# Activation tables loaded by hand, a gated branch in two steps, another bank order, spread transposes and paired attention scores in a two-layer decoder trunk

### Which function is being tuned?

```python
for l in range(2):
    h = x @ w_in[l]                   # q | k | v | gu | gv | sb | sc | sh
    attn = swa_attend(q, k, v)        # exp(q k / 8 + bias) @ v / sum, window 128, 8 heads on 2 kv heads
    gm   = gu * (tril(W_s) @ layer_norm(gv) + b_s)            # chunks of 128 positions
    scv  = sb * causal_dwconv(sc * sh)
    gates = sigmoid(x @ w_gate[l] + b_gate[l])                # three gates
    merged = gates[0] * (attn @ p_attn) + gates[1] * (gm @ p_gmlp) + gates[2] * (scv @ p_conv)
    x = layer_norm(ALPHA * x + merged @ w_o[l])
    a, g = split(causal_dwconv(x @ w_up[l]) + b)
    x = layer_norm(ALPHA * x + (silu(g) * a) @ w_down[l])
```

### What does the change do?

- ScalarE's table sets are loaded by an instruction of the kernel's own (`table`), when the set differs from the one before. A square root becomes exp(-0.5 ln(v + eps)) on ScalarE, in the same set as the exponentials, and the reciprocals on VectorE go.
- The layer norm of gv is a step `gv` (matmul, statistics) and a later step `gvn` (scaling); `gm` comes later too.
- `take` gives a bank left over by a pair only to steps of the sample tokens, and drops it once the turn has passed.
- The transposes of the later tiles stand between the first columns of the mixer and of the feed-forward part. The state transposes `fsts` of group 0 come one column later, and the last two of a half in the down stage.
- Attention's two scores of a key block (both kv heads) go to a pair of banks. One exponential and one multiplication 1024 wide take them: 124 pairs in all.

```diff
@@ -244,7 +246,7 @@
 
 
     def take(self, s, n, freed):
-        if n == 1 and self.bank_hole is not None:
+        if s[-1] == "S" and self.bank_hole is not None:
             b = self.bank_hole
             self.bank_hole = None
         else:
@@ -252,6 +254,8 @@
             if n == 2 and b % 2:
                 self.bank_hole = b
                 b = (b + 1) % 8
+            elif n == 2 and self.bank_hole in (b, b + 1):
+                self.bank_hole = None
             self.bank_next = (b + n) % 8
         before = []
         for i in range(n):
@@ -286,28 +290,34 @@
         o, T, P = [], self.tiles(g), self.pts(g)
         T2, P2 = self.rest(g)
         o += [("tr", g, l, 0, t) for t in T[:4]]
-        o += [("fm", g, l, "q", c, "A") for c in range(4)] + [("fm", g, l, "k", 0, "A")]
-        o += [("tr", g, l, 0, t) for t in T2]
+        o += [("tr", g, l, 0, t) for t in T2[:-3]]
+        o += [("fm", g, l, "q", 0, "A"), ("fm", g, l, "q", 1, "A"), ("tr", g, l, 0, T2[-3])]
+        o += [("fm", g, l, "q", 2, "A"), ("fm", g, l, "q", 3, "A"), ("tr", g, l, 0, T2[-2])]
+        o += [("fm", g, l, "k", 0, "A"), ("tr", g, l, 0, T2[-1])]
         for p in P2:
             o += [("fm", g, l, "q", c, p) for c in range(4)] + [("fm", g, l, "k", 0, p)]
         if g == 0:
             o += [("sldld", g, l)]
         o += [("kv", g, l, t) for t in T]
         if (g, l) == (0, 0):
-            o += [("gpst", 0, 0), ("gpst_s", 0, 0)]
+            o += [("tabE",), ("gpst", 0, 0), ("gpst_s", 0, 0)]
         cols = [("gu", c) for c in range(4)] + [("sb", c) for c in range(4)]
         pr = []
+        gm = [("gm", g, l, t) for t in T]
         for n, (nm, c) in enumerate(cols):
-            if n == 7:
-                pr.append([("gv", g, l, T[-1]), ("gm", g, l, T[-1] - 2)])
+            gv = {7: T[7:-1] + [T[-1]]}.get(n, [])
+            for t in gv:
+                pr.append([("gvn", g, l, t - 1), ("gv", g, l, t)])
             pr.append([("fm", g, l, nm, c, p) for p in P])
-            if n < len(T) - 1:
-                pr.append([("gv", g, l, n)] + ([("gm", g, l, n - 2)] if n >= 2 else []))
+            if n > 0:
+                pr[-1] = [("gvn", g, l, n - 1 if n < 7 else T[-1])] + pr[-1]
+            if n >= 4:
+                pr[-1] += gm[2 * (n - 4):2 * (n - 4) + 2] if n < 7 else gm[6:7]
+            if n < 7:
+                pr.append([("gv", g, l, n)])
             if n == 3 and g == 0:
                 pr.append([("sck", g, l)])
-        pr[-1] += [("gm", g, l, T[-1] - 1)]
-        pr.append([("ucin", g, l)] + ([("ucin_s", g, l)] if g == 0 else []))
-        pr.append([("gm", g, l, T[-1])])
+        pr.append([("ucin", g, l)] + ([("ucin_s", g, l)] if g == 0 else []) + gm[7:])
         for c in range(4):
             pr.append([("fm", g, l, "sc", c, p) for p in P])
             pr.append([("fm", g, l, "sh", c, p) for p in P] + [("cv", g, l, c, p) for p in P])
@@ -372,15 +382,16 @@
             o += [("sffn", g, l, 6 * hf), ("sffl", g, l, 6 * hf + 2)]
         if hf == 0:
             o += [("tr", g, l, 1, t) for t in T[:4]]
-            for p in ["A"] + P2:
+            o += [("tr", g, l, 1, t) for t in T2[:-3]]
+            o += col(J[0], "a", "A") + col(J[0], "g", "A") + [("tr", g, l, 1, T2[-3])]
+            o += col(J[1], "a", "A") + [("tr", g, l, 1, T2[-2])]
+            o += col(J[1], "g", "A") + [("tr", g, l, 1, T2[-1])]
+            o += self.glu(g, l, J[0], "A")
+            for p in P2:
                 for j in J[:2]:
                     for w in ("a", "g"):
                         o += col(j, w, p)
-                    if p != "A" and j == J[1]:
-                        o += self.glu(g, l, J[0], p)
-                if p == "A":
-                    o += self.glu(g, l, J[0], p)
-                    o += [("tr", g, l, 1, t) for t in T2]
+                o += self.glu(g, l, J[0], p)
             late = [(J[1], "A")] + [(J[1], p) for p in P2]
         else:
             for w in ("a", "g"):
@@ -409,23 +420,24 @@
             if hf == 0:
                 o += [("xadd", g, l, 0, t) for t in ([n - 2] if n < 8 else T[6:])]
             if g == 0 and n % 2 == 1:
-                o += [("fsts", g, l, 6 * hf + n // 2)]
+                states = [("fsts", g, l, 6 * hf + n // 2)]
         if g == 0:
             o += [("sffn", g, l, 6 * hf + 5)] + ([("sffl", g, l, 7)] if hf == 0 else [])
         for p in ["A"] + P2:
             o += col(J[9], "a", p)
+            o, states = o + states, []
             for jj, pp in late:
                 o += self.glu(g, l, jj, pp)
             o += col(J[9], "g", p) + col(J[10], "a", p) + self.glu(g, l, J[9], p) + col(J[10], "g", p)
             late = [(J[10], p)]
-            if p == "S":
-                o += [("fsts", g, l, 6 * hf + 4), ("fsts", g, l, 6 * hf + 5)]
         self_late = sum([self.glu(g, l, jj, pp) for jj, pp in late], [])
         return o, self_late
 
     def steps_down(self, g, l, hf, late):
         o, T = [], self.tiles(g)
         o += [("dn", g, l, hf, 0, 0)] + late + [("dn", g, l, hf, 1, 0)]
+        if g == 0:
+            o += [("fsts", g, l, 6 * hf + 4), ("fsts", g, l, 6 * hf + 5)]
         prev = None
         for t in T:
             o += [("dn", g, l, hf, t, 1 if t < 2 else 2)]
@@ -697,11 +709,11 @@
             elif k == "as":
                 _, g, l, t = s
                 for ci in ([1] if self.first_p(g) and t == 0 else [0, 1]):
+                    u = s + (ci,)
+                    b, before = self.take(u, 2, ("act_exp", u))
+                    for w in before:
+                        e.wait_ge(*w)
                     for gI in range(2):
-                        u = s + (gI, ci)
-                        b, before = self.take(u, 1, ("act_exp", u))
-                        for w in before:
-                            e.wait_ge(*w)
                         for v in self.over(("fm", g, l, "q", 3), t * 128, 128) + self.over(("fm", g, l, "k", 0), t * 128, 128):
                             e.wait_ge(*sg("act_fm").at(v))
                         lo, hi = gI * 64, gI * 64 + 64
@@ -712,15 +724,16 @@
                             kt = self.kcar[lo:hi, l, :]
                         else:
                             kt = self.kT[lo:hi, (t - 1) * 128:t * 128]
-                        e.matmul(ps[:, b, :], lhsT=kt, rhs=self.ar[lo:hi, 0:4, t * 128:(t + 1) * 128],
-                                 start=True, stop=True).then_inc(*sg("pe_as").up(u))
+                        r = e.matmul(ps[:, b + gI, :], lhsT=kt, rhs=self.ar[lo:hi, 0:4, t * 128:(t + 1) * 128],
+                                     start=True, stop=True)
+                    r.then_inc(*sg("pe_as").up(u))
             elif k == "pv":
                 _, g, l, t = s
                 b, before = self.take(s, 2, ("dve_at", s))
                 for w in before:
                     e.wait_ge(*w)
                 cs = [1] if self.first_p(g) and t == 0 else [0, 1]
-                e.wait_ge(*sg("dve_pt").at(("as", g, l, t, 1, 1)))
+                e.wait_ge(*sg("dve_pt").at(("as", g, l, t, 1)))
                 e.wait_ge(*sg("dve_v").at(("kv", g, l, t)))
                 if 0 in cs and t == 0:
                     e.wait_ge(*sg("dve_car").at(("kvcar", g - 1, l)))
@@ -886,11 +899,20 @@
 
 
 
+    def table(self, e, name):
+
+        if self.act_set != name:
+            e.preload_act_table_set(name)
+            self.act_set = name
+
     def act(self, e):
         sg, dm, ps = self.sg, self.dm, self.ps
         for s in self.order:
             k = s[0]
             if k == "init":
+                self.table(e, LN_EXP)
+            elif k == "tabE":
+                s = ("init",)
                 for i in range(2):
                     e.wait_ge(*dm("tab%d" % i).at(s))
                     e.activation(self.E[:, i, :], self.tw(i), AF.Exp).then_inc(*sg("act_E").up(i))
@@ -935,19 +958,20 @@
             elif k == "as":
                 _, g, l, t = s
                 for ci in ([1] if self.first_p(g) and t == 0 else [0, 1]):
-                    for gI in range(2):
-                        u = s + (gI, ci)
-                        e.wait_ge(*sg("pe_as").at(u))
-                        if t >= 2:
-                            e.wait_ge(*sg("pe_pv").at(("pv", g, l, t - 2)))
-                        e.activation(self.tb[:, (t % 2) * 4 + gI * 2 + ci, :], ps[:, self.bank[u], :], AF.Exp,
-                                     scale=0.125).then_inc(*sg("act_exp").up(u))
+                    u = s + (ci,)
+                    e.wait_ge(*sg("pe_as").at(u))
+                    if t >= 2:
+                        e.wait_ge(*sg("pe_pv").at(("pv", g, l, t - 2)))
+                    self.table(e, LN_EXP)
+                    e.activation(self.wide((t % 2) * 2 + ci), self.pss(self.bank[u], 1024), AF.Exp,
+                                 scale=0.125).then_inc(*sg("act_exp").up(u))
             elif k in ("sa0", "sa1"):
                 _, g, l = s
                 for gI in range(2):
```

(67 more changed lines are left out.)

### What does the profiler show before the change?

How to read it: one execution, slowest core, us unless ns; L and a number is a source line. 1 busy time by engine, 2 the same in 40 slices (tenths; PEclk the granted TensorE clock), 3 DMA queues, 4 the chain that set the end, 5 groups by cost and what they waited for, 6 DMA issues and landing times.

```text
span 4739.1 us, 73341 instructions; the slowest of 8 cores (4703.1 to 4739.1 us)
## 1 busy us (share of the span) xinstructions
PE 4287.0 (90%) x22842; PEld 2033.0 (43%) x22842; DVE 2738.2 (58%) x3807; ACT 1947.6 (41%) x3286; POOL 972.1 (21%) x1246
## 2 busy tenths in 40 slices
PE   6898988888888899989999899989999799989998
PEld 3454444444344344444444344444444344444444
DVE  2547464636565646655556647555556547555557
ACT  4325344424444325452445326452345425353344
POOL 0002220101320005310152004210042004411053
PEclk8898898899999999989999999999999899999999
DMA  7377353356354222212234122202233122211221
GB/s 158 86 178 154 73 132 69 82 124 161 94 116 127 79 97 85 69 45 89 89 109 134 45 105 85 70 28 78 92 107 116 50 88 89 92 42 68 100 75 67
DMA packets 114529, 443.92 MB, mean 94 GB/s; under 512 B 21386, under 2 KB 31154, under 8 KB 91058
## 3 DMA queue, kind: packets, MB, share of 16 engines
q0 software_dynamic: 65552, 295.98, 23.4%
q1 hardware_dynamic: 48610, 143.25, 9.0%
HBM read 429.55 MB, written 95.62 MB: 111 GB/s over the span
## 4 chain that ended last, share of the span: by engine, by line
PE 73%; DVE 10%; issue 8%; ACT 4%; DMA 3%; DVEq 0%; SPq 0%; POOL 0%; ACTq 0%; POOLq 0%
PE ps L634 48%; PE ps L804 12%; PE ps L658 7%; PE ps L787 2%; DVE x_tok L1154 1%; DVE x_tok L1432 1%; DMA wr<-wpk 1%; DVE tw L1452 1%; ACT xT L911 1%; DVE tb L1220 1%; DVE gvst L1253 1%; DVE tw L1264 1%; PE ps L607 1%; PE ps L680 1%; DMA tw<-tabs 1%
## 5 line engine op out<-in xcount | busy, mean ns | idle before, releaser
L634 PE MATMUL ps<-xT,wr 128*128 128x512 bf16 (+1 forms) x12816 | 2722.3, 372 | 217.0 <-ACT xT L911 87.0
L634 PEld LDWEIGHTS ps<-xT,wr 128*128 128x128 bf16 x12816 | 1217.5, 100 | 1642.9 <-issue 413.8
L1031 ACT ACTIVATE tw<-ps,prm 128x1024 f32<-128x1024 f32 (+1 forms) x448 | 457.1, 1021 | 711.9 <-PE ps L634 705.9
L1452 DVE SCALAR_TENSOR_TENSOR tw<-ps,prm,tw 128x1023 f32<-128x1023 f32 (+1 forms) x448 | 471.4, 1052 | 379.3 <-ACT upc L1051 179.2
L804 PE MATMUL ps<-ar 128*128 128x512 bf16 x2904 | 654.2, 387 | 6.5 <-ACT stg L995 5.5
L1007 ACT ACTIVATE tb<-ps,prm 128x1024 bf16<-128x1024 f32 (+1 forms) x200 | 215.9, 1079 | 726.6 <-PE ps L634 726.5
L1561 POOL TENSOR_TENSOR ar<-tw 128x1024 bf16<-128x1024 f32 (+1 forms) x224 | 423.6, 1893 | 373.2 <-ACT tw L1061 184.6
L1454 DVE SCALAR_TENSOR_TENSOR tw<-ps,prm,tw 128x1022 f32<-128x1022 f32 (+1 forms) x448 | 471.6, 1053 | 48.2 <-DVE tw L1452 1.8
L1518 POOL DMA_DIRECT2D wr<-wscr x198 | 110.2, 557 | 1643.4 <-PE ps L658 714.2
L804 PEld LDWEIGHTS ps<-ar 128*128 128x128 bf16 x2904 | 286.3, 99 | 356.4 <-issue 48.1
L658 PE MATMUL ps<-ar,wr 128*128 128x512 bf16 (+1 forms) x1728 | 382.7, 361 | 0.0
(11 more groups left out here) (171 smaller groups left out, 3412.5 us busy)
## 6 DMA issues: line engine op xcount, KB each, us to landing
wr<-wscr POOLq DMA_DIRECT2D x108, 1024.0 KB, 5.4
wr<-wscr POOLq DMA_DIRECT2D x72, 768.0 KB, 4.5
wr<-wpk POOLq DMA_DIRECT2D x36, 1024.0 KB, 10.8
wscr<-wr SPq DMA_DIRECT2D x36, 1024.0 KB, 4.4
wr<-wpk POOLq DMA_DIRECT2D x24, 768.0 KB, 7.3
wscr<-wr SPq DMA_DIRECT2D x24, 768.0 KB, 4.2
ar<-wdscr POOLq DMA_DIRECT2D x12, 1536.0 KB, 8.6
x_tok<-xp SPq DMA_DIRECT2D x32, 512.0 KB, 5.1
```

The source lines that it names most:

```text
L634: r = e.matmul(ps[:, b + h // 512, 0:m], lhsT=W[:, kc, c0:c0 + 128], rhs=self.xT[:, kc, t0 + h:t0 + h + m], start=(kc == 0), stop=(kc == 7))
L1031: e.activation(c, P, AF.Identity, bias=self.p_fcb(l, col), scale=self.p_fcw(l, 2, col)).then_inc(*sg("act_up").up(s))
L1452: e.scalar_tensor_tensor(c[:, 1:n], P[:, 0:n - 1], w1, c[:, 1:n], ALU.mult, ALU.add).then_inc(*sg("dve_tap1").up(s))
```

### How fast was the old version?

| | |
|---|---|
| time, median of three runs | 4725.72 us (4723.72 to 4798.91) |
| profiled execution | 4740.71 us |
| its span (slowest core, core 4) | 4739.1 us |
| spans of the eight cores | 4703.1 to 4739.1 us |
| mean granted clock of the cores | 0.955 to 0.966 |
| TensorE matmul busy | 4287.0 us (90%) |
| VectorE busy | 2738.2 us (58%) |
| ScalarE busy | 1947.6 us (41%) |
| GpSimd busy | 972.1 us (21%) |

### What was predicted before the run?

TensorE was taken to bound the kernel, with matmuls 90% of the span and waiting 10%. The terms 45 + 20 + 45 + 110 = 220 us, kept at 70%, gave 155 us off 4725.72 us: 4570 us, range 4490 to 4665 us.

### What happened to the run time?

Faster: a run takes 5.0% less time than it did.

The kernel before took 4723.7, 4725.7 and 4728.7 us, the kernel after 4489.5, 4490.7 and 4493.5 us, a ratio of 0.9503 with a 95% interval of 0.9482 to 0.9525. That is 4490.8 us against the 4725.72 us that the prediction started from, 235 us less. In several other executions the cores of one die (0 to 3 or 4 to 7) had a lower clock and a longer span; their times are left out and only the cores of the other die are read, as in the profiled executions of the kernel after, where core 4 is shown, and of the run with the loads put back, where it is core 0.

A forecast was written before the change was run, and what follows sets the result against it.

The forecast's parts named there:

- The mixers: Eight mixers, each with 28 us of TensorE idle time and lost clock; half expected back in each, 110 us.
- The loads: In the mixers: 105 table loads of 1.283 us for gv and attention, most to go; no separate gain given.
- The second: In the mixers: VectorE no longer stands in order behind ScalarE's square root; part of the 110 us.
- The third: In the mixers' attention: a tile needs two wide exponentials instead of four; part of the 110 us.
- the clock's share: Lost clock regained: 20 us over eight feed-forward starts, and half of 5 us in each mixer, before the 70%.
- the terms 45, 45 and 110 us: Expected gains: 45 us at transposed-tile waits, 45 us at group 0's state transposes, 110 us in eight mixers.
- the discount for waits that come back elsewhere: Whole sum: VectorE is already busy 62.88 of 100 us in a mixer, so 70% of 220 us is kept, 155 us.
- danger: At attention's scores: pairs need two free neighbouring banks at once and a skipped bank stays empty; no gain counted.
- The feed-forward starts: First columns wait for ScalarE's transposed-tile copy, 65 us in 16 waits; spreading transposes removes 45 us, plus 20 us of clock.
- The state transposes: Group 0: 59.0 us in 24 waits for the copy just ahead; one column of slack removes 45 us.
- The way to the other side: Attention scores: 124 pairs waiting 1.5 us more add 186 us against 65 saved, 4847 us; slower by over 2%: chance 0.06.

### Why the prediction came out as it did

The prediction was 4570 us, with a range of 4490 to 4665 us; the kernel takes 4490.8 us, at the very lower edge. The direction was right, and the sum came out 80 us short.

**The main cause is the table loads.** ScalarE loaded a table 140 times and now 33 times. Putting 107 loads back into the new kernel and nothing else brought it from 4490 to 4623 and 4627 us, and the table part alone (loads by hand, roots as logarithm and exponential) brought the old kernel from 4724 to about 4601 us. So 124 to 135 of the 235 us come from 137 us of loading taken away from ScalarE, although it was busy for only 41% of the span. All 107 loads stood in the mixers, and there they count nearly in full: two lanes of short steps, projections and attention, meet on ScalarE, and a load stands ahead of the root of gv or between a score and its exponential. One stretch of the old kernel shows it:

```profile
2614.64 0.69 DVE L1253 BATCH_NORM_STATS2 gvst<-ps 128x6 f32<-128x512 f32 x1
2615.43 0.18 DVE L1255 BATCH_NORM_AGGREGATE gvst<-gvst 128x2 f32<-128x6 f32 x1
2615.69 1.28 ACT L975 ACT_TABLE_LOAD   x1 [1.77 <-DVE gvst L1255]
2616.98 0.20 ACT L975 ACTIVATE gvst<-gvst 128x1 f32<-128x1 f32 x1
2617.09 0.57 ACT L969 COPY ar<-ps 128x512 bf16<-128x512 bf16 x1
2617.29 0.17 DVE L1257 RECIPROCAL gvst<-gvst 128x1 f32<-128x1 f32 x1 [1.68 <-ACT gvst L975]
2617.46 0.75 DVE L1264 SCALAR_TENSOR_TENSOR tw<-ps,gvst,glnbc 128x512 f32<-128x512 f32 x1
...
2618.57 1.16 PE L634 MATMUL ps<-xT,wr 128*128 128x512 bf16 x4 [3.85 <-DVE tw L1264]
```

The statistics of gv end at 2615.61 us, a load of 1.28 us and the root follow, VectorE takes the reciprocal and reads the bank, and TensorE, idle for 3.85 us, starts its projection. The Trainium skill ("ScalarE: Activation LUTs", section "Table sets: the hidden batching unit") has the exponential and the logarithm in one set and the square root in another; the counts 140 and 33 agree.

**The mixers: right in size, right in one of three causes.** In 100 us of an old mixer TensorE was idle for 23 us and lost 5 us to the clock; the prediction expected half of these 28 us back in each of eight mixers, 110 us. Measured: 123 us in the six prompt mixers, and 3 us in group 0's two, so the total of 126 us is near and its spread over the mixers is not. It gave three causes. The loads were the right one. The second was that VectorE stood in order behind ScalarE's root. It did, for 90.2 us in 66 waits in the old kernel:

```profile
DVE gvst L1257 <- ACT gvst L975: 90.2, 66, 1.7
```

and that wait is gone. But moving the scaling to a later step was worth nothing, and together with the later gm it costs time: with both back in their old places the new kernel took 4487.7 us in one execution, and cores 4 to 7 of that kernel spanned at most 4461 to 4469 us in six executions, against 4487 to 4492 us of the kernel after. That accounts for most of what group 0 lost: taking the loads away in the old kernel made its two mixers some 30 us shorter (373 us), in the new kernel they are as long as before (397 to 402 us), and with gv in one step 375 to 386 us. In the new kernel each of them ends with a wait of 6.9 us that the one-step kernel does not have. Nor did the reciprocal cost anything in the new kernel, as the loads cost some 133 us with it and without it; in the old kernel the hop was taken away only together with the loads, so its share there stays open. The third was the wide exponentials, which are worth nothing either: with 512-wide scores the new kernel took 4478 to 4488 us. (The 15.2 us that the prediction put at the attention products are waits of the score matmuls.)

**The step that failed is the size of the clock's share.** The prediction took 20 us of clock back at the feed-forward starts and half of 5 us in each mixer, 20 us more, and kept 70% of that: 28 us. Measured are about 100 us. On core 5, whose matmul records are complete in both traces, TensorE's busy time fell from 4277.9 to 4176.6 us with the same matmuls, 101 us. The granted clocks say the same: span times the missing clock is 4724.4 x 0.044 = 208 us in the old kernel and 4476.6 x 0.023 = 103 us in the new one. The waits were sized nearly right in sum. Of the terms 45, 45 and 110 us, with a share of about 90 in the last, the prediction removed 180 us of them and kept 70%, 126 us; TensorE's idle time on core 5 fell from 446.5 to 300.0 us, 146 us. So the discount for waits that come back elsewhere was near for the waits, and the clock's share was more than three times what was kept. Waits that are new: 19.5 us for a load of states, and 21.6 us in one place. There ScalarE, which works in order, waits 26.1 us for a DMA ahead of a copy of states that the change had moved into the down stage, and the norms stand behind it:

```profile
ACT stg L1023 <- DMA fcs<-stg: 26.1, 1, 26.1
DVE x_tok L1466 <- ACT tb L1043: 25.4, 1, 25.4
...
PE ps L619 <- DVE tb L1475: 21.6, 1, 21.6
```

**A term was missing: the bank order.** The prediction named it only as a danger. With the bank order alone the old kernel took 4677.6 us in one execution, about 47 us less; part of that is clock, so it is not to be added to the clock's share above. It was not undone in the new kernel. It gives 26 us in the six prompt output stages (213.2 to 187.2 us) and 48 us in the prompt mixers, and takes 18 us back in group 0's first merge and some 28 us in the first up stages. The gains in the mixers are not additive: the loads alone gave 94 us there and the banks alone 48 us, together 142, and the whole change gave 123.

**The feed-forward starts: half of what was expected.** The prediction put 65 us of waits for transposed tiles, 16 waits, at the starts of the feed-forward parts, and expected 45 us of them and 20 us of clock back. Only eight of the 16 stand there, 50.6 us in all; the other eight, 14.4 us, are in the mixers. At the feed-forward starts of the new kernel 29.2 us are left, so 21 us of waits went. (The sum over the whole kernel fell from 87.0 to 37.3 us, but 24 us of it, at the start of the program, only changed their name.) One start of the old kernel had one long wait, and of the new kernel two short ones. Before, group 2 layer 1:

```profile
PE ps L634 <- ACT xT L911: 6.3, 1, 6.3
```

after:

```profile
PE ps L646 <- ACT xT L934: 4.3, 2, 2.2
```

The first up stages of the prompt groups gained 23 us, waits and clock together, and 37 us against the old kernel with only the banks changed. The spread transposes and the state transposes were not run alone, so their shares are read from the traces and not tested; the table part alone gave 124 us and the bank order alone 47 us, which leaves about 64 of the 235 us to everything else.

**The state transposes: right where they act, but partly given back.** 59.0 us of waits went, 45 were expected; 15 us came back at once, as the wait of the neighbouring columns for VectorE grew from 23.7 to 38.3 us. Group 0's up stages gained 40 and 20 us, and its second down stages lost 16 us to the 21.6 us wait above. Part of the 40 us is particular to this core: in layer 0 the first up stage of group 0 ran at a clock of 0.72 to 0.83 on core 4 of the old kernel and took 138.4 us, against 125.2 us on core 0.

**The way to the other side** was that a pair of banks costs each of 124 score pairs a further 1.5 us, 186 us. Measured, the pairs cost 1 to 16 us in all. The 65 us that this way sets against them as saved outside the mixers leave out the 45 us of the state transposes; by the prediction's own terms it is 110 us, or 77 us at 70%.

### What carries over to other kernels?

Count the table loads of ScalarE per stage, not its busy share over the kernel: an engine busy for 41% still set the pace where two lanes of short steps met on it, and 107 loads of 1.283 us were worth 124 to 135 us of the whole. A root as exp(-0.5 ln(v + eps)) puts a norm and an attention exponential into one set. When buffers are handed out in turn by a host-side list, read the waits of each stage again after any change of the list: with the bank order alone one merge went from 137 to 155 us although none of its own steps had changed. Undo each part of a change by itself: a later step that looked like a help cost about 25 us. And removed waits of TensorE can be worth more than their length: here, on a core with complete records, 146 us of idle time went and 101 us of clock came back with them.

### What did the runs show of the hardware that was not expected?

A table load of the set that is already there costs its 1.283 us in full: with 107 such loads put back, ScalarE's 140 loads took 179.6 us. Four exponentials 512 wide, back to back, took 2.06 us and two 1024 wide 1.94 us, although one of them is listed with 605 and 1024 ns: neighbours overlap, and the mean of one is not its price.
